# Latent key products moved to the head of a hybrid convolution and latent attention layer

**Profiler page.** The page is one execution under the profiler, slowest core; times in us unless marked ns, Lnnn a source line. Parts: engine busy times, 40 slices in busy tenths (PEclk is TensorE's granted clock), DMA queues, the critical chain, the costliest instruction groups (busy, mean ns, idle before and its releaser), DMA issues.

```text
span 562.5 us, 9233 instructions; the slowest of 8 cores (557.5 to 562.5 us)
## 1 busy us (share of the span) xinstructions
PE 497.1 (88%) x3542; PEld 472.3 (84%) x3542; DVE 373.4 (66%) x709; ACT 267.9 (48%) x517; POOL 68.9 (12%) x78
## 2 busy tenths in 40 slices
PE   0258968999999999999999798899999999979995
PEld 0148868999999999999998797787988899879974
DVE  2898699777789765545578877654544444487674
ACT  2354545656665634445445437244343333565352
POOL 1442994000000000000303122000000000000000
PEclk9999978999999999999999889889999999989998
DMA  8996684999898855698544331020000000425742
GB/s 211 328 332 198 261 230 170 278 319 293 248 267 275 225 186 169 179 326 241 151 129 140 107 119 38 2 94 20 1 1 1 2 1 1 146 79 164 236 126 75
DMA packets 24651, 89.54 MB, mean 159 GB/s; under 512 B 3232, under 2 KB 3360, under 8 KB 23712
## 3 DMA queue, kind: packets, MB, share of 16 engines
q1 hardware_dynamic: 24608, 88.95, 50.6%
HBM read 84.75 MB, written 4.19 MB: 158 GB/s over the span
## 4 chain that ended last, share of the span: by engine, by line
PE 60%; DVE 15%; ACT 4%; issue 4%; DVEq 0%; ACTq 0%
PE psum L1535 18%; PE psum L1536 17%; PE psum L1537 17%; DVE w_lo L728 3%; PE psum L1676 2%; ACT f_hi L859 2%; PE psum L1660 1%; PE psum L1662 1%; DVE f_lo L728 1%; DVE lat L1209 1%; DVE lat L1341 1%; DVE qt_lo L728 1%; PE psum L1606 1%; DVE m_a L1499 1%; DVE qr_s L728 1%
## 5 line engine op out<-in xcount | busy, mean ns | idle before, releaser
L1535 PE MATMUL psum<-h_lo,w_hi 128*128 128x256 f32 (+1 forms) x424 | 124.7, 294 | 20.9 <-POOL h_lo L728 14.1
L1536 PE MATMUL psum<-h_hi,w_lo 128*128 128x256 f32 (+1 forms) x424 | 123.6, 292 | 0.0
L1537 PE MATMUL psum<-h_hi,w_hi 128*128 128x256 f32 (+1 forms) x424 | 122.9, 290 | 0.0
L728 DVE TENSOR_TENSOR w_lo<-raw,w_hi 128x1024 fp32r<-128x1024 f32 (+1 forms) x67 | 82.6, 1233 | 42.8 <-ACT w_hi L859 42.3
L1535 PEld LDWEIGHTS psum<-h_lo,w_hi 128*128 128x128 f32 x424 | 82.8, 195 | 22.9 <-issue 14.2
L1536 PEld LDWEIGHTS psum<-h_hi,w_lo 128*128 128x128 f32 x424 | 82.8, 195 | 0.0
L1537 PEld LDWEIGHTS psum<-h_hi,w_hi 128*128 128x128 f32 x424 | 82.5, 195 | 0.0
L859 ACT ACTIVATE w_hi<-raw 128x1024 fp32r<-128x1024 f32 (+1 forms) x67 | 69.3, 1035 | 19.2 <-PE psum L1537 12.1
L1405 DVE TENSOR_REDUCE row_max<-psum 128x1 f32<-128x512 f32 (+3 forms) x40 | 24.4, 611 | 51.5 <-PE psum L1662 31.5
L1027 ACT ACTIVATE pt_hi<-psum 128x512 fp32r<-128x512 f32 (+3 forms) x38 | 21.0, 553 | 55.2 <-PE psum L1676 55.2
L1535 PE MATMUL psum<-kw_lo,w_hi 128*128 128x320 f32 x128 | 41.4, 324 | 4.5 <-DVE w_lo L728 4.5
(11 more groups left out here) (262 smaller groups left out, 1259.0 us busy)
## 6 DMA issues: line engine op xcount, KB each, us to landing
raw<-in_w SPq DMA_DIRECT2D x49, 512.0 KB, 5.1
raw_b<-in_w SPq DMA_DIRECT2D x18, 512.0 KB, 7.8
ada_raw<-in_wada SPq DMA_DIRECT2D x16, 512.0 KB, 12.0
raw<-in_xt SPq DMA_DIRECT2D x16, 512.0 KB, 3.9
raw<-in_xall SPq DMA_DIRECT2D x10, 512.0 KB, 6.7
raw<-in_mo SPq DMA_DIRECT2D x8, 512.0 KB, 3.8
raw<-in_wo SPq DMA_DIRECT2D x8, 512.0 KB, 3.6
raw_b<-in_xall SPq DMA_DIRECT2D x6, 512.0 KB, 4.8
```

The lines of the kernel that those rows point to most:

```text
L728: return eng.tensor_tensor(out_, x, hi.bitcast(F32), ALU.subtract)
L1535: pe.matmul(out_, a[0], b[1], start=start, stop=False)
L1536: pe.matmul(out_, a[1], b[0], start=False, stop=False)
L1537: return pe.matmul(out_, a[0], b[0], start=False, stop=stop)
```

**Starting point.**

| | before |
|---|---|
| median of 3 executions | 565.42 us (563.63 to 579.61) |
| span of the profiled execution, slowest core | 562.5 us |
| TensorE (PE) matmul busy | 497.1 us, 88% |
| TensorE weight load (PEld) busy | 472.3 us, 84% |
| VectorE (DVE) busy | 373.4 us, 66% |
| ScalarE (ACT) busy | 267.9 us, 48% |
| GpSimd (POOL) busy | 68.9 us, 12% |
| read from HBM, mean rate | 84.75 MB, 158 GB/s over the span |
| spans of the 8 cores | 557.5 to 562.5 us |

**Reference program.**

```python
mod = c @ w_ada + b_ada
shift, scale, gate = jnp.split(mod, 3, axis=-1)
h = rms_norm(x, g_pre) * (1.0 + scale) + shift
proj = h @ w_in
(a_v, a_b, a_c, a_z, q_lat, kv_lat, k_rope, b_z, gate_a, gate_b) = jnp.split(proj, SPLIT_POINTS, axis=-1)
y_a = short_conv_branch(a_v, a_b, a_c, a_z, conv_w, w_conv_out)      # silu(z) * B * conv3(C * v), then a projection
# latent attention: q = rms_norm(q_lat) @ w_uq ; k, v = rms_norm(kv_lat) @ w_ukv ; rotary on q_pe and k_rope
y_b = mla_branch(q_lat, kv_lat, k_rope, b_z, cos, sin, g_q, w_uq, g_kv, w_ukv, w_mla_out)
m = sigmoid(gate_a) * y_a + sigmoid(gate_b) * y_b
x = x + gate * rms_norm(m @ w_out, g_post)
# x is 2048 x 1024 float32; q_lat has 384 columns, kv_lat 256, k_rope 64; 8 heads
```

**Patch.** The 16 key units come first. Their weights are scaled on load, 128 rows of the model dimension at a time, as each scale column is done (`column`, `key_high`, `key_low`, `key_rope`); tiles of `w_ada`'s scale half and of `x` are loaded in turn, and the products of the first six blocks run in a triangle as both arrive. The row `c` is loaded once and spread over the partitions by a TensorE product. The shift half is summed between the key tiles, and `h` for the own tokens is made at the end of the key units. The key units leave PSUM unscaled; the token's root, the bias, the norm, the rotation and the split into parts follow as extras behind the gate units, and so do the query and transpose units but for the last. The gate third of `w_ada` is summed by VectorE inside attention, two tiles in each of four query blocks.

```diff
-START_LOADS = [("ada", 0), ("ada", 1), ("ada", 2), ("ada", 3), ("w1", 0), ("ada", 4), ("ada", 5), ("w1", 1), ("ada", 6),
...
+KEY_LOADS = [("ada", 0), ("kw", 0), ("xt", 0), ("ada", 1), ("xt", 1), ("ada", 2), ("xt", 2), ("ada", 3), ("xt", 3), ("kw", 1),
+             ("ada", 4), ("xt", 4), ("ada", 5), ("xt", 5), ("ada", 6), ("ada", 7), ("xt", 6), ("xt", 7), ("xt", 8), ("xo", 0),
+             ("own", 0), ("own", 1), ("ada", 8), ("ada", 9), ("xt", 9), ("ada", 10), ("ada", 11), ("xt", 10), ("ada", 12),
+             ("ada", 13), ("xt", 11), ("ada", 14), ("ada", 15), ("xt", 12)]
+KEY_PRODUCTS = []
+for _m in range(EARLY):
+    KEY_PRODUCTS += [(_b, _m) for _b in range(_m)] + [(_m, _k) for _k in range(_m + 1)]
+for _b in range(EARLY):
+    KEY_PRODUCTS += [(_b, _k) for _k in range(EARLY, KD)]
...
 def _plan():
+    for b in range(SB):
+        _unit("kv", b, ("xt", b))
...
+            if kind == "ya":
+                if j == 0:
+                    _extra("token_root", 0)
+                else:
+                    for b in range(SB * (j - 1) // 7, SB * j // 7):
+                        _extra("level", b)
...
+            if kind == "gb":
...
+                if j in (1, 3, 5):
+                    g = j // 2
+                    for a in (*range(KL), KL):
+                        _unit("kt", (g, a))
...
+                if j in (4, 6):
+                    p = j // 2 - 2
+                    for h in (2 * p, 2 * p + 1):
+                        _unit("q", h, ("uq", p))
...
+MODULATE = {3: (0, 1), 4: (2, 3), 5: (4, 5), 6: (6, 7)}
...
+                if i in (1, 2) and u in MODULATE:
+                    steps.append(("modulate", u, MODULATE[u][i - 1]))
+                if (u, i) == (7, 1):
+                    steps.append(("columns", 0, 0))
+                if u == 8 and i in (1, 2):
+                    steps.append(("gg", 0, i - 1))
...
+            dve.wait_ge(crow_up, 1)
+            for k in range(KD):
+                modulation(k)
+                column(k)
+                if 1 <= k <= EARLY:
+                    prepare(("xt", k - 1))
+                key_low(k)
+            prepare(("xt", EARLY))
+            prepare(("xt", EARLY + 1))
+            prepare(("xt", EARLY + 2))
+            shift(0)
...
+            shift(3)
+            prepare(("xt", 11))
+            dve.wait_ge(ro_root, 1)
+            newton(r_o[:, 2, :], r_o[:, 1, :], r_o[:, 0, :], ro_step, 2)
...
+            shift(7)
+            prepare(("xt", 15))
+            for k in range(4):
+                h_low(k)
...
+                elif what == "modulate":
...
+                    dve.scalar_tensor_tensor(out=junk2[:], in0=raw_tile(s), scalar=1.0, in1=c_row2[:], op0=ALU.mult,
+                                             op1=ALU.mult, accum_out=ada[:, 2 * KD + i:2 * KD + i + 1]).then_inc(gate_done, 1)
...
+            for b, k in KEY_PRODUCTS:
                 if k == 0:
-                    split_ready(n)
...
+                    split_ready(b)
+                if b == 0 or k >= EARLY:
+                    pe.wait_ge(kw_low, k + 1)
+                    pe.wait_ge(kwr_step, 3 * k + 3)
+                ins = key_product(b, k)
...
+                        if (kind, i) == ("qlat", 0):
+                            pe.wait_ge(hlo_ready, k + 1)
```

More of the change, by code:

```diff
@@ L82 @@
 RING, RING_F = 3, 5
-RING_START = 6
-START = RING + RING_START
 AHEAD = 2
+ADA_RAW = 4
+SLOTS = 7
+RING_SLOT = 2
+EARLY = 6
+HALF_K = KD // 2
+KEY_LOADS = [("ada", 0), ("kw", 0), ("xt", 0), ("ada", 1), ("xt", 1), ("ada", 2), ("xt", 2), ("ada", 3), ("xt", 3), ("kw", 1),
[7 more added lines that the diff above has]
+    KEY_PRODUCTS += [(_b, _k) for _k in range(EARLY, KD)]
 UNITS = []
 TILES = []
[L90 to L97, removed]
-START_LOADS = [("ada", 0), ("ada", 1), ("ada", 2), ("ada", 3), ("w1", 0), ("ada", 4), ("ada", 5), ("w1", 1), ("ada", 6),
[L100 to L105, removed]
 EXTRA = {}
@@ L135, in _plan @@
             if kind == "ga":
[L136 to L165, removed]
+                if j < 2:
+                    TILES.append(("stat", SB - 2 + j))
@@ new lines, in _plan @@
+                if j < 4:
+                    _extra("bias", j)
+                if j == 5:
+                    _unit("kvb", 0)
+                    _extra("stats", 0)
+            if kind == "ya":
[4 more added lines that the diff above has]
+                        _extra("level", b)
+            if kind == "zz":
+                if j == 0:
+                    _extra("mean", 0)
+                if j == 1:
+                    _extra("root", 0)
+                if j == 2:
+                    _extra("newton", 0)
+                if j >= 2:
+                    for b in range(SB // 4 * 3 * (j - 2) // 6, SB // 4 * 3 * (j - 1) // 6):
+                        _extra("gain", b)
+                if j % 2:
+                    _unit("qr", (j // 2 % 2, j // 4), ("qr", j // 4))
+                if j in (4, 6):
+                    _unit("qrt", (j // 2 - 2, 0))
@@ L168, in _plan @@
+    for p in (2, 3):
+        for h in (2 * p, 2 * p + 1):
+            _unit("q", h, ("uq", p))
     half = HEADS // 2
@@ L172, in _plan @@
                 _unit("qt", (h, a), ("uk", h // 4))
-    EXTRA[len(UNITS) - 1] = [(SB // 4 - 1, 1)]
 _plan()
-KW_BEHIND = [("w1", 20 + 4 * part) for part in range(KL + 1)]
-LAST_GATE = [t for t in W_TILES if t[0] == "w1"][-1]
+FIRST = len([u for u in UNITS if u[0] in ("kv", "oss", "orb")])
+SPILL_Z = ("w1", KQ + 7 * KD + 2)
+SPILL_B = ("uk", 0)
 W_FINAL = len(W_TILES)
+for _j in range(KD):
+    TILES.append(("gate", _j))
 for _t in [("uv", i) for i in range(2)] + [("mo", i) for i in range(KD)] + [("wo", i) for i in range(KD)]:
@@ L267, in attention_steps @@
 def attention_steps():
-    steps = [("scores", -1, i) for i in range(len(CHUNKS[0]))] + [("gain", 0, 0)]
+    steps = [("scores", -1, i) for i in range(len(CHUNKS[0]))]
     late = []
@@ L296 @@
 STEPS = attention_steps()
-TURNS = {s[0:1] + s[1:]: n for n, s in enumerate(x for x in STEPS if x[0] in ("turn", "out", "key"))}
+TURNS = {s[0:1] + s[1:]: n for n, s in enumerate(x for x in STEPS if x[0] in ("turn", "out", "key", "gg"))}
 P_LAST = {}
@@ L362, in build @@
         q_rope1 = at("q_rope1", R + 6, [4, P])
-        lat3 = at("lat3", R, [4, KVW])
+        c_row2 = at("c_row2", R, [D])
+        junk2 = at("junk2", R + 4, [D])
+        diag = at("diag", R + 4, [KD, P])
         zgate2 = at("zgate2", R, [KD, OWN])
         R += 8
-        for n in range(2):
-            start_hi.append(at(f"start_hi{n}", R + 8 * n, [1024], F32R))
-            start_lo.append(at(f"start_lo{n}", R + 8 * n + 4, [1024], F32R))
+        x_slot(0, R)
+        x_slot(1, R + 8)
         raw_b = at("raw_b", R, [RAW, 1024])
@@ L423, in build @@
[L423 to L434, removed]
+        x_slot(6, R)
+        ada_raw = [at(f"ada_raw{n}", R + 8 + 4 * n, [D]) for n in range(ADA_RAW)]
+        h_f = at("h_f", R + 24, [KD, EXT])
+        squares = at("squares", R + 33, [KD, P])
+        junk_o = at("junk_o", R + 37, [1024])
+        kw_raw = at("kw_raw", R + 64, [KD * KVW])
@@ new lines, in build @@
+        c_row = at("c_row", R + 74, [D])
+        kv_part = at("kv_part", R + 78, [KVW])
+        q_sq = at("q_sq", R + 32, [KQ, OWN])
+        y_hi = at("y_hi", R, [KD, OWN], F32R)
+        y_lo = at("y_lo", R + 8, [KD, OWN], F32R)
+        gate_a = at("gate_a", R + 16, [KD, OWN])
+        junk_a = at("junk_a", R + 24, [1024])
+        pos_i = at("pos_i", R + 35, [TABLE], I32)
+        pos_f = at("pos_f", R + 35.125, [TABLE])
+        inv_f = at("inv_f", R + 35.25, [HALF])
+        ang = at("ang", R + 28, [TABLE, HALF])
@@ L436, in build @@
+        turns = at("turns", R + 35.5, [TABLE, HALF])
+        part = at("part", R + 37.75, [TABLE, HALF])
+        s_half = at("s_half", R + 40, [TABLE, HALF])
+        iota_f = at("iota_f", R + 79.5, [P])
+        for n in range(3):
+            x_hi[RING_SLOT + n], x_lo[RING_SLOT + n] = w_hi[:, n, :], w_lo[:, n, :]
         kT_hi = at("kT_hi", R, [KL, SEQ], F32R)
@@ L617, in tile_in, with key_weights, key_rope_weights, by_latent @@
             return raw_tile(s)[:, 0:tile_width(t)]
+        def key_weights(tile, k):
+            return tile[:, 0:KL * D].rearrange("p (a k n) -> p a k n", a=KL, k=KD)[:, :, k, :]
+        def key_rope_weights(k):
+            return kw_raw[:, KL * D + k * ROPE:KL * D + (k + 1) * ROPE]
+        def by_latent(tile):
+            return tile.rearrange("p (a n) -> p a n", a=KL)
         def stop_at(n):
@@ L638, in load_ada, with load_keys @@
                 if i >= ADA_RAW:
-                    before = i - ADA_RAW
-                    by_pool = sum(m <= before for m in BY_POOL)
-                    if before in BY_POOL:
-                        sp.wait_ge(prod_ready, by_pool)
-                    else:
-                        sp.wait_ge(ada_done, before + 1 - by_pool)
-                sp.dma_start(ada_raw[i % ADA_RAW][:], wada[i]).then_inc(ada_in[i % ADA_RAW], 16)
```

(185 more changed lines are left out.)

548 lines of the change are left out of this document (240 added, 308 removed).

**Estimate beforehand.** The prediction took the matmul engine to bound the kernel, with its lost time at the head and around the old key units. Terms of 16 plus 5 less 4 gave about 17 us gained, 548 us, range 535 to 560.

**After the run.** Run time went up by 4.2%.

The changed kernel takes 588.61 us (median of 4, 586.61 to 591.29) against 571.71 us of the kernel before in the same rounds (563.63 to 579.61). The ratio is taken from the fast executions alone (589.65 and 586.61 us changed, 565.42 and 563.63 us before) and is 1.0418, with a 95% interval from 1.0282 to 1.0554.

What follows compares the result with a forecast made beforehand.

Steps and rivals of the forecast that it cites:

- Keys first start early: At the head: key units need only some 1.7 MB to begin, so the first key product comes at 12 to 13 us.
- VectorE sets the end of the key units, at 75 to 78 us: Key units: VectorE's modulations, subtractions and small operations, about 69 us, outlast 59 us of loads and 50 us of matmul work.
- The head gains 15 to 20 us: Key units at the head: 50 us of matmul work done by 75 to 78 us gives back 15 to 20 us.
- The forecast's yardstick: Head of the kernel before: 50 us of matmul work done only at about 93 us, another 3 to 4 us lost to the clock.
- Leveling keys and making queries behind the gate units gains 4 to 7 us: Gate stage and old key and query units: moving that work behind full gate units gains 4 to 7 us.
- Attention loses 3 to 5 us to the sums over the gate third of `w_ada`: Attention: eight modulations, 11 us of VectorE, stand in the softmax chain and cost 3 to 5 us.
- The strongest way to slower: VectorE, in order, stalls on ScalarE and loads, keys end near 100 us, modulations hold up each row maximum; about 572 us.

**Why the prediction was wrong.**

The forecast was 548 us, 17 us faster; measured were 588.6 us, slower by 4.2%. The main cause is the order of work on engines that take it in program order. Two such orders cost 35.5 us on cores whose clock stays at 1.00 behind the head (full-clock cores), more than the whole loss: with small steps of ScalarE moved ahead of a late tile at the head (and four small loads moved back), and the sums of squares and rotary units regrouped in the gate stretch, the same change ran in 552.6 us beside 580.3 us of the kernel before, and its full-clock cores took 534.1 us instead of 569.6 us, against 560.0 us of the kernel before. Without these orders the change would have gained more than was forecast.

- **Keys first start early: right, by size a little off.** The first key product was put at 12 to 13 us and came at 15.0 us on core 1; TensorE is busy for 29.0 us by 45 us, where the kernel before has 13.3 us.
- **"VectorE sets the end of the key units, at 75 to 78 us": wrong, and the step that failed first.** The last key product came at 102.9 us on a full-clock core, and VectorE was busy for 54.6 us up to then, where the sum had about 69 us. The sum added up VectorE's work and the bytes as if each ran without a break; from 60 to 100 us VectorE was busy for 23.5 of 40 us and the DMA engines for 0.44. VectorE waited 11.1 us for one sum of squares and 12.1 us for one root, each behind a copy on ScalarE that waited for a tile, and the loads of later tiles waited for VectorE. With ScalarE's order alone mended the keys ended at 87 to 90 us and full-clock cores gained 14.2 us; with four small loads moved too, 15.9 us. What holds the keys some 10 us past the forecast even then was not separated.
- **The head gains 15 to 20 us: wrong, it gained nothing.** The first gate unit (`ga`), which follows the same projections in both kernels but for the keys, leaves PSUM at 214.6 us on core 1 instead of 161.2 us: 53.4 us later, for key units that were put at 50 us of matmul work. The forecast's yardstick was also a little generous: it put 50 us of matmul work in the kernel before at 93 us and added 3 to 4 us for the clock, but TensorE's busy time there passes 50 us at 89 us, so that the clock was counted twice.
- **Leveling keys and making queries behind the gate units gains 4 to 7 us: wrong.** The gate units had spare VectorE and ScalarE time, but the added work stood between a unit's end and the next tile's copy. From 240 to 320 us TensorE was busy for 59.8 of 80 us, where the kernel before has 76.5 us. Sums of squares one unit later gave 8.2 us; with rotary units side by side too, so that their weight tile leaves its place, it was 12.6 us more.
- **Attention loses 3 to 5 us to the sums over the gate third of `w_ada`: too much.** The score products span 130.5 us instead of 133.7 us at a higher clock; at the same mean clock (0.96), with both orders mended, they span 135.1 us. The 9.7 us of eight sums (1215 ns each) went into VectorE's idle time; TensorE waits 2.2 us for the softmax's probabilities in both kernels.
- **The strongest way to slower** named the stall of VectorE on ScalarE and loads with the keys' end near 100 us, which is what the head did, but priced it at 572 us. That is 1.2% over the kernel before, outside the band of over 2% slower to which the forecast gave a chance of 0.08. Its second half, sums that hold up row maxima in attention, did not happen; the loss in the gate stretch was not in it.
- **What no term held: the clock.** Six of eight cores had a granted clock of 0.81 behind the head, and the slowest core's attention began 21.6 us later than core 1's. On full-clock cores the change costs 9.6 us (569.6 against 560.0 us), 1.7%; the rest of the measured 4.2% goes with that clock. It does not need the gaps at the head: with both orders mended four cores still showed 0.81 to 0.83, and one of them fell from 1.00 to 0.81 between 35 and 45 us, in a stretch from 30 to 60 us in which TensorE had no gap. Whether the changed kernel draws it more often than the one before is open: of the executions in the same rounds, five of 11 of the kernel before took 562.6 to 565.4 us, its time without the low clock, and all nine of the changed kernel had low cores.

The page "PSUM — Partial Sum Buffer" of the Trainium skill (section "Engine vs sequencer instructions") says that the queues of ScalarE and VectorE are strictly first in, first out. The trace agrees: the root, 0.19 us of work whose input was ready at 67.9 us, started at 82.99 us, 0.97 us after the key tile's copy that had waited 6.35 us.

**What to carry to other kernels.**

When a stage is moved ahead, adding up each engine's work gives only a floor: write down the program order of every engine, and look for short steps that another engine needs and that stand behind a wait for a load. Work put "behind" a busy engine is free only if its waits do not stand before the next tile's copy, and a tile shared by two units should be used by them in a row when few places hold the tiles.
